# Two u dots of delay for some of VectorE's steps, and none for the rest

## The chip, the cores and the metric

The kernel runs on one core of a Trainium2 chip. A core has five engines that run on their own instruction streams, in order: TensorE (PE), VectorE (DVE), ScalarE (ACT), GpSimd (POOL) and SyncE (SP). They meet through semaphores. The metric is the device time of one execution in microseconds; the time before is the median of three runs.

## The reference, cut to what matters

One layer of a streaming encoder is computed for 1024 prompt tokens and 32 sample tokens that share all weights: projections of `x`, rotary positions, sparse attention that picks its keys by an indexer, gated linear attention, a merge of both branches, a residual sum with layer norm, and then a retrieval over 16384 experts:

```python
def peer(h, w_pq, pk1, pk2, pu, pv):
    q = (h @ w_pq).reshape(n, P_HEADS, 2, P_HALF)
    s1 = jnp.einsum('nhd,hkd->nhk', q[:, :, 0], pk1)
    s2 = jnp.einsum('nhd,hkd->nhk', q[:, :, 1], pk2)
    v1, i1 = lax.top_k(s1, P_TOPK)
    v2, i2 = lax.top_k(s2, P_TOPK)
    ...
    sc, j = lax.top_k(cand, P_TOPK)
    e = jnp.take_along_axis(cidx, j, axis=-1)
    g = jax.nn.softmax(sc, axis=-1)
    ue = pu[e]
    ve = pv[e]
    a = jax.nn.gelu(jnp.einsum('nhkd,nd->nhk', ue, h))
    return jnp.einsum('nhk,nhkd->nd', g * a, ve)
```

Each token fetches 8 x 16 = 128 rows of `pu` and as many of `pv`, each of 1024 float32. A last residual sum and layer norm follow.

## The kernel before, in words

Tokens are cut into nine tiles (eight of 128, one of 32), and the tiles into four sets: tiles 0 and 1, 2 and 3, 4 and 5, and 6 to 8. A set goes through the mixer together (projections, attentions, merge, residual, norm, queries and key rounds); a tile goes through the retrieval alone.

The whole program is one list of steps, the common order (`whole_plan`). Every engine walks this list from front to back and does its own share of each step. Its backbone are nine periods: period p holds the 128 dots `("u", p, k)` of tile p, evenly mixed with the 32 steps `("v", p-1, i)` of the tile before, and beside them, spread by estimated weights, the mixer and the picks of later sets (the side work). Side work runs in periods 0 to 5; periods 6 and 7 have only picks beside them, and period 8 nothing.

- A u dot: POOL fetches one row of `pu` for each of 128 tokens by an indirect DMA into one of six buffers (`u_rows`, 128x1024 float32; it waits until the dot that used the buffer six dots ago is done), and DVE multiplies it by `h1` and sums it (L1739).
- A v step: POOL fetches the rows of `pv` of four tokens into eight buffers (`v_rows`, L811), and PE sums them (L1078).
- `z`: PE projects a block of 128 columns, DVE multiplies it by cosine and sine (rotary products, L1437, L1438), PE joins both (`r`).
- `mg`: for each of eight column blocks f, PE makes two gate products (i = 0, 1, taken off by ACT) and two branch products (i = 2, 3); DVE multiplies the last two by the gates (merge products, L1598) and adds them (L1601).
- `out`: PE multiplies the merged rows by the output weights, DVE adds the residual (L1611, L1614). `ln`: DVE's first layer norm (L420 to L432); PE turns its result (`ht`) for the queries.
- `qy`, `ks`: PE makes a query block and its key scores, ACT copies them (L1328, L1330), DVE takes the best 16 (key rounds, L1630 to L1637). `pick`: DVE's top 16 of the candidates and the look-up of experts.
- `ix`, `rd`, `bias`, `lg`, `fin`: indexer scores, rounds of eight that choose keys, mask, logits (L1573) and division of the sparse attention on DVE. `pre`, `dec`, `c1`, `c2`, `sf`, `ms`: the linear attention.

Weights come block by block over SP's queue into three slots (`w_blocks`). PE's products rotate through five banks (`ring`).

DVE alone doesn't walk the common order as it stands, but the list that `vector_order` makes of it. From the 17th dot of tile 0 on, a step that is no dot is put into `held` with the number `LAG`; each dot that follows lowers the numbers by one and lets out the steps at zero or below; a period's end (`w`, `cols`, `y`) lets out all. With `LAG = 0` the number is looked at only behind the next dot. So every DVE step stands one dot later than in the common order.

Of the kernel before, what the change touches and what calls it, by code (L numbers as in the profile page):

```python
# [59 lines left out]
BATCH = 4  # L60
BANKS = 5
WSLOTS = 3
LAG = 0
SPARE_PE, SPARE_DVE, SHARE_0 = 2.0, 1.6, 0.7


# [368 lines left out]
def vector_order(plan):  # L435


    out, held = [], []
    first = plan.index(("u", 0, PH * PK // 8))
    for i, s in enumerate(plan):  # L440
        if i < first:
            out.append(s)
        elif s[0] == "u":
            out.append(s)
            held = [(x, n - 1) for x, n in held]
            while held and held[0][1] <= 0:
                out.append(held.pop(0)[0])
        elif s[0] in ("w", "cols", "y"):
            out += [x for x, _ in held] + [s]
            held = []  # L450
        else:
            held.append((s, LAG))
    return out + [x for x, _ in held]


def streaming_step(nc, io):
# [78 lines left out]
    with ExitStack() as ctx:  # L535
# [117 lines left out]
        with nc.Block() as block:  # L653
# [766 lines left out]
            def _(dve):  # L1420
# [347 lines left out]
                dve.memset(Sc[:], 0.0).then_inc(const_set, 1)  # L1768
                dve.wait_ge(const_in, 16 * 7)
                for s in vector_order(plan):  # L1770
                    if s[0] == "z":
                        rotary(s, *s[1:])
# [104 lines left out]
```

How the kernel before makes its waits and increments, by code:

```python
    def wait(self):  # L132
        if self.n:
            self.eng.wait_ge(self.sem, self.n)
# [281 lines left out]
def layer_norm(dve, link, x, st, mv, gain, offset, R, root_asked, root_given, nth):  # L416
    for c in range(2):
        link.add(dve.bn_stats(st[0:R, c * 6:c * 6 + 6], x[:, c * 512:(c + 1) * 512]))
    link.wait()
    link.add(dve.bn_aggr(mv[0:R, 0:2], st[0:R, :]))
    link.wait()
    dve.tensor_scalar(mv[0:R, 1:2], mv[0:R, 1:2], EPS, None, ALU.add).then_inc(root_asked, 1)
    dve.wait_ge(root_given, nth + 1)
    link.add(dve.reciprocal(mv[0:R, 1:2], mv[0:R, 1:2]))
    link.wait()
    link.add(dve.tensor_scalar(x, x, mv[0:R, 0:1], mv[0:R, 1:2], ALU.subtract, ALU.mult))
    link.wait()
    link.add(dve.tensor_tensor(x, x, gain[0:R, :], ALU.mult))
    link.wait()
    return dve.tensor_tensor(x, x, offset[0:R, :], ALU.add)
# [228 lines left out]
                def load(n):  # L661
                    s, i = blocks[n]
                    x = n % WSLOTS
                    w = wts[:, x, 0:KD * P].rearrange("p (k n) -> p k n", k=KD)
                    if n >= WSLOTS:
                        sp.wait_ge(ps_ready, block_done(n - WSLOTS))
                        if n - WSLOTS in stored:
                            sp.wait_ge(w_out[x], stored[n - WSLOTS])
                    m = kept_as(n)
                    if m is not None:
                        sp.wait_ge(w_out[m % WSLOTS], stored[m])
                        sp.dma_start(wts[:, x, 0:width_of(n)], packed[m][:, 0:width_of(n)]).then_inc(w_in[x], 16)
                        return
```

## Time and profile before

| | before |
|---|---|
| median of three runs | 4224.35 us (4223.22 to 4230.67) |
| profiled execution | 4229.13 us, its span 4227.3 us |
| PE busy | 2624.5 us (62%) |
| DVE busy | 2565.5 us (61%) |
| POOL busy | 2434.2 us (58%) |
| ACT busy | 502.4 us (12%) |
| bytes over DMA | 1327.20 MB, mean 314 GB/s |

A busy share is a mean over stretches with different limits: periods 0 to 5 with their side work last from 464.6 to 3190.8 us, and the periods behind them have almost none. How a stretch is limited has to be read from its own rows.

### The profile page before, as it was taken

To read this page: it belongs to the slowest core of one execution; us is meant where nothing else is said; L and a number is where in the kernel's file an instruction comes from. 1 tells how busy PE (TensorE), PEld (TensorE's weight loads), DVE (VectorE), ACT (ScalarE), POOL (GpSimd) and SP (SyncE) were. 2 spreads that over 40 slices of the span, in tenths; PEclk is the share of its full clock that TensorE was granted. 3 is DMA by queue.
4 is the path that set the end of the run, shared out by engine and by line. 5 is a ranking of instruction groups with operands and counts; after the bars stand their busy time and mean duration, and the time that the engine had idled before them with its cause. 6 is when DMAs were issued, how large, how long until landed. Compare 5 with 4: busy or idle time off the path is not lost.

```text
span 4227.3 us, 37978 instructions
## 1 busy us (share of the span) xinstructions
PE 2624.5 (62%) x12614; PEld 1582.6 (37%) x12614; DVE 2565.5 (61%) x5983; ACT 502.4 (12%) x1153; POOL 2434.2 (58%) x2187
## 2 busy tenths in 40 slices
PE   8898165598838668888276657798752323233444
PEld 6687144357505334666043334457420000000000
DVE  2214879944796996447949998344796555555211
ACT  2311011220101112201011112210100000000000
POOL 0011344445676665456756766366676777777774
PEclk8698576689958676899676777689875555555665
DMA  6286576789988997799888998599988999999997
GB/s 189 90 270 210 190 238 227 283 292 396 392 322 336 348 364 275 273 403 391 312 308 303 360 332 297 205 343 383 362 338 320 365 352 381 349 356 374 382 371 277
DMA packets 455263, 1327.20 MB, mean 314 GB/s; under 512 B 60304, under 2 KB 144720, under 8 KB 455072
## 3 DMA queue, kind: packets, MB, share of 16 engines
q0 software_dynamic: 314352, 1145.73, 73.0%
q1 hardware_dynamic: 140720, 179.06, 12.4%
q8 instruction: 104, 1.70, 0.2%
q14 instruction: 87, 0.71, 0.0%
HBM read 1280.13 MB, written 44.49 MB: 313 GB/s over the span
## 4 chain that ended last, share of the span: by engine, by line
PE 35%; DVE 24%; POOL 16%; DMA 14%; issue 9%; ACT 2%; SPq 0%; DVEq 0%; POOLq 0%; ACTq 0%
PE ring L842 14%; POOL v_rows L811 9%; DMA v_rows<-in_pv,expert_by_token 9%; PE acc L1078 8%; DVE u_rows L1739 7%; POOL u_rows L801 6%; PE ring L978 4%; PE ring L848 3%; DVE stage L1553 3%; DVE m L1551 2%; DMA u_rows<-in_pu,expert 2%; DMA w_blocks<-packed_weights 2%; PE turns L998 2%; PE ring L988 1%; DVE one_hot L1717 1%
## 5 line engine op out<-in xcount | busy, mean ns | idle before, releaser
L801 POOL DMA_INDIRECT u_rows<-in_pu,expert x1056 | 1225.8, 1161 | 1015.4 <-DVE dots L1739 720.9
L1739 DVE CUSTOM_DVE_ANT_0 u_rows<-u_rows,h 128x1024 f32<-128x1024 f32 x1056 | 1267.5, 1221 | 590.8 <-DMA u_rows<-in_pu,expert 574.9
L1078 PE MATMUL acc<-v_rows,columns 128*32 128x512 f32 x4224 | 810.1, 906 | 985.8 <-DMA v_rows<-in_pv,expert_by_token 980.7
L811 POOL DMA_INDIRECT v_rows<-in_pv,expert_by_token x1056 | 1170.3, 1108 | 360.8 <-issue 297.6
L842 PE MATMUL ring<-xT_sb,w_blocks 128*128 128x256 f32 (+1 forms) x3296 | 828.0, 410 | 66.5 <-DMA w_blocks<-packed_weights 32.2
L842 PEld LDWEIGHTS ring<-xT_sb,w_blocks 128*128 128x128 f32 x3296 | 658.5, 203 | 239.8 <-issue 87.8
L1078 PEld LDWEIGHTS acc<-v_rows,columns 128*32 128x32 f32 x4224 | 160.0, 143 | 1490.9 <-issue 1480.4
L817 POOL DMA_DIRECT2D packed_weights<-w_blocks x71 | 37.9, 534 | 397.9 <-DMA w_blocks<-in_w_in 196.0
L1551 DVE MAX8 m<-stage 128x8 f32<-128x384 f32 (+6 forms) x209 | 182.9, 875 | 1.3
L1553 DVE MATCH_REPLACE8 stage<-m,stage 128x384 f32<-128x384 f32 (+6 forms) x209 | 180.0, 861 | 0.0
L1598 DVE TENSOR_TENSOR stage<-stage,ring 128x256 f32<-128x256 f32 (+1 forms) x64 | 27.4, 429 | 249.6 <-PE ring L842 249.6
L1573 DVE CUSTOM_DVE_ANT_0 stage<-ring,stage 128x128 f32<-128x128 f32 (+8 forms) x72 | 54.1, 752 | 200.1 <-PE ring L978 135.3
L998 PE MATMUL turns<-V,stage 128*128 128x64 f32 x576 | 113.5, 353 | 49.0 <-ACT stage L1269 48.9
L998 PEld LDWEIGHTS turns<-V,stage 128*128 128x128 f32 x576 | 103.0, 263 | 83.2 <-ACT stage L1269 69.1
L848 PE MATMUL ring<-w_blocks,stage 128*128 128x128 f32 (+1 forms) x1152 | 133.0, 276 | 1.0 <-DVE stage L1601 1.0
L848 PEld LDWEIGHTS ring<-w_blocks,stage 128*128 128x128 f32 (+1 forms) x1152 | 128.8, 183 | 11.5 <-issue 6.7
L1630 DVE MAX8 key_top<-key_scores 128x8 f32<-128x128 f32 (+1 forms) x288 | 71.3, 284 | 100.3 <-ACT key_scores L1328 76.9
L925 PE MATMUL ring<-stage 32*128 32x128 f32 x264 | 88.6, 468 | 57.1 <-DVE stage L1447 28.6
L978 PE MATMUL ring<-kT,aqT 64*128 64x512 f32 (+3 forms) x192 | 117.9, 743 | 7.9 <-issue 6.3
L1057 PE MATMUL turns<-ident_sb,expert_f 128*128 128x128 f32 (+1 forms) x9 | 4.1, 458 | 181.1 <-DVE weight L1688 179.3
L1352 ACT COPY columns<-weight_by_token 128x16 f32<-128x16 f32 x66 | 13.4, 217 | 751.7 <-PE acc L1078 751.4
L925 PEld LDWEIGHTS ring<-stage 32*128 32x128 f32 x264 | 55.8, 287 | 96.9 <-PE ring L925 32.2
(199 smaller groups left out, 2638.2 us busy)
## 6 DMA issues: line engine op xcount, KB each, us to landing
w_blocks<-packed_weights SPq DMA_DIRECT2D x162, 512.0 KB, 6.8
packed_weights<-w_blocks POOLq DMA_DIRECT2D x54, 512.0 KB, 4.8
w_blocks<-packed_weights SPq DMA_DIRECT2D x48, 576.0 KB, 7.0
w_blocks<-in_w_in SPq DMA_DIRECT2D x40, 512.0 KB, 5.2
u_rows<-in_pu,expert POOLq DMA_INDIRECT x1056, 6.5
v_rows<-in_pv,expert_by_token POOLq DMA_INDIRECT x1056, 6.5
packed_weights<-w_blocks POOLq DMA_DIRECT2D x16, 576.0 KB, 4.4
w_blocks<-in_w_pq SPq DMA_DIRECT2D x16, 512.0 KB, 3.8
```

What stands on the lines that cost most here:

```text
L801: pool.indirect_dma_start(out=U[:, n % RU, :], out_offset=None, in_=io["pu"], in_offset=bass.IndirectOffsetOnAxis(ap=expert[:, t % 3, k:k ...
L811: pool.indirect_dma_start(out=VR[:, n % RV, :], out_offset=None, in_=io["pv"], in_offset=bass.IndirectOffsetOnAxis(ap=eT[:, t % 4, tk:tk + ...
L842: last = pe.matmul(out[:, 0:N], w[:, kk, :], rhs[:, kk, 0:N], start=(kk == 0), stop=(kk == kn - 1))
L848: last = pe.matmul(out[0:ROWS[t], j * width:(j + 1) * width], lhs[:, kk, loc(t)], w[:, kk, 0:width], start=(kk == 0), stop=(kk == KD - 1))
L925: last = pe.matmul(ps[:, i * P:(i + 1) * P], kl[GC * i:GC * (i + 1), j, :], gv[GC * i:GC * (i + 1), h % 2, j, :], start=True, stop=True)
L978: last = pe.matmul(pairs[0:R, n % 2, a:b], l[base:base + HD, :], keys[base:base + HD, a:b], start=True, stop=True)
L998: last = pe.matmul(po[0:R, m % 2, :], prT[0:b - a, valued[s] % 2, (c % 4) * P:(c % 4) * P + R], vals[0:b - a, c, (h // GROUP) * HD:(h // G ...
L1078: last = pe.matmul(acc[TS * c:TS * (c + 1), half * 512:(half + 1) * 512], cols[:, x, c, a:a + TS], VR[:, n % RV, half * 512:(half + 1) * 5 ...
L1551: mix.add(dve.max(best, x))
L1553: mix.add(dve.match_replace(x, best, x, GONE))
L1630: link.add(dve.max(values(x)[:, lo:lo + 8], work(x)))
L1739: dve.tensor_tensor_reduce(U[:, n % RU, :], U[:, n % RU, :], h1[:, home(t), :], 1.0, 0.0, ALU.mult, ALU.add, dots[:, t % 2, k:k + 1]).then ...
```

## The change

`LAG` becomes 2, and two lists are added. A step of a kind in `LATER` (merge products, residual sums, rotary products, key rounds) is held until two dots have passed. A kind in `NOT_VECTOR` has no work on DVE and is left out of DVE's list. Any other step lets out all that is held, and then stands at its own place in the common order.

```diff
-LAG = 0
+LAG = 2
+LATER = ("mg", "out", "z", "ks")
+NOT_VECTOR = ("load", "gf", "cs", "r", "viw", "kout", "gv", "gr", "tp", "vl", "rows", "ht", "qy", "v", "ystore")
...
         elif s[0] in ("w", "cols", "y"):
             out += [x for x, _ in held] + [s]
             held = []
+        elif s[0] in LATER:
+            held.append((s, LAG))
+        elif s[0] in NOT_VECTOR:
+            continue
         else:
-            held.append((s, LAG))
+            out += [x for x, _ in held] + [s]
+            held = []
     return out + [x for x, _ in held]
```

No instruction is added or removed on any engine, and the orders of PE, ACT, POOL and SP stay as they are.

## Rows read from the trace of the kernel before

**Rows 1.** Windows of periods 1 and 6; columns as in the first line.
```profile
core 0: us, PE busy (x) PEld busy (x) DVE busy (x) ACT busy (x) POOL busy (x), PEclk, DMA share, GB/s
822.80:1296.80 474.00, 342.07 (x1778) 225.28 (x1782) 317.99 (x882) 60.33 (x152) 299.72 (x258) 0.80 0.93 345
...
3190.80:3567.50 376.70, 114.98 (x518) 22.39 (x522) 196.57 (x383) 6.57 (x15) 292.16 (x261) 0.57 0.97 364
```

**Rows 2.** DVE's waits in periods 0 to 5: us in total, times, longest.
```profile
DVE stage L1598 <- PE ring L842: 172.2, 45, 11.5
DVE stage L1573 <- PE ring L978: 112.5, 33, 8.7
DVE stage L1437 <- PE ring L842: 66.3, 24, 9.3
DVE h L1611 <- PE ring L848: 61.9, 23, 5.6
DVE u_rows L1739 <- DMA u_rows<-in_pu,expert: 57.7, 31, 6.2
...
DVE key_top L1630 <- ACT key_scores L1328: 31.9, 16, 5.7
DVE stage L1538 <- ACT ring L1251: 30.7, 4, 18.1
```

**Rows 3.** Windows by stage: merge, residual, key rounds (set 1); linear attention, logits (set 2).
```profile
923.00:1011.00 88.00, 86.33 (x435) 66.47 (x437) 36.17 (x70) 5.49 (x15) 46.59 (x43) 1.00 0.95 364
1011.00:1045.00 34.00, 33.58 (x296) 29.64 (x288) 14.82 (x29) 1.50 (x2) 20.94 (x19) 1.00 1.02 403
...
1074.00:1180.00 106.00, 82.86 (x428) 58.30 (x420) 81.37 (x318) 12.47 (x34) 72.72 (x67) 0.91 1.01 396
...
1363.00:1618.00 255.00, 167.99 (x820) 98.37 (x813) 239.20 (x438) 47.09 (x89) 161.87 (x152) 0.74 0.91 342
1618.00:1741.00 123.00, 103.88 (x426) 60.98 (x424) 48.01 (x107) 32.45 (x82) 56.61 (x55) 0.64 0.68 241
```

**Rows 4.** Windows of set 3's rotary products and of set 2's norms.
```profile
2137.00:2178.00 41.00, 41.00 (x197) 28.45 (x196) 17.56 (x35) 3.16 (x12) 20.54 (x21) 1.00 0.96 368
...
1890.00:1902.00 12.00, 6.07 (x28) 2.25 (x24) 11.12 (x19) 1.37 (x4) 5.45 (x5) 0.70 0.92 354
1902.00:1914.00 12.00, 10.69 (x52) 8.83 (x56) 6.30 (x12) 2.19 (x5) 9.56 (x9) 0.86 0.87 297
```

**Rows 5.** PE's waits from 923 to 1011 us: total, times, longest.
```profile
PE ring L842 <- DMA w_blocks<-packed_weights: 1.7, 3, 0.6
```

**Rows 6.** Timeline of DVE, set 2's last residual sum and first norm.
```profile
1879.15 0.48 DVE L1611 SCALAR_TENSOR_TENSOR h<-h,ring 128x128 f32<-128x128 f32 x2 [2.18 <-PE ring L848]
1879.56 1.22 DVE L1739 CUSTOM_DVE_ANT_0 u_rows<-u_rows,h 128x1024 f32<-128x1024 f32 x1
...
1888.10 1.23 DVE L1739 CUSTOM_DVE_ANT_0 u_rows<-u_rows,h 128x1024 f32<-128x1024 f32 x1 [6.17 <-DMA u_rows<-in_pu,expert]
...
1889.25 1.28 DVE L420 BATCH_NORM_STATS2 ln_st<-h 128x6 f32<-128x512 f32 x2
...
1894.68 1.22 DVE L1739 CUSTOM_DVE_ANT_0 u_rows<-u_rows,h 128x1024 f32<-128x1024 f32 x1
```

**Rows 7.** The same place of set 1.
```profile
1044.61 0.42 DVE L1611 SCALAR_TENSOR_TENSOR h<-h,ring 128x256 f32<-128x256 f32 x1 [0.86 <-PE ring L848]
...
1048.35 1.23 DVE L1739 CUSTOM_DVE_ANT_0 u_rows<-u_rows,h 128x1024 f32<-128x1024 f32 x1 [2.17 <-DMA u_rows<-in_pu,expert]
...
1049.49 1.28 DVE L420 BATCH_NORM_STATS2 ln_st<-h 128x6 f32<-128x512 f32 x2
```

**Rows 8.** The same place of set 3.
```profile
2947.16 0.42 DVE L1611 SCALAR_TENSOR_TENSOR h<-h,ring 128x256 f32<-128x256 f32 x1 [1.59 <-PE ring L848]
...
2948.66 1.22 DVE L1739 CUSTOM_DVE_ANT_0 u_rows<-u_rows,h 128x1024 f32<-128x1024 f32 x1 [0.89 <-DMA u_rows<-in_pu,expert]
...
2951.10 1.28 DVE L420 BATCH_NORM_STATS2 ln_st<-h 128x6 f32<-128x512 f32 x2
```

## The prediction

> **What bounds the kernel now.** I began with the windows by period. Period 1, with side work, takes 474.0 us, period 6, nearly without, 376.7 us [rows 1]. Both fetch as many rows, so side work costs some 97 us per period, and the change can only touch that: in periods 0 to 5, of which the last three periods are no part. Next the waits of VectorE in those periods [rows 2]. Its dots hardly wait for fetched rows (57.7 us over 6 x 128 dots). It waits for products: 172.2 us at merge products, 66.3 at rotary products, 61.9 at residual sums, 31.9 at key rounds (332 us together, all kinds that the change delays), and 112.5 at logits and 30.7 at indexer scores, which it does not delay. So VectorE's own list, busy or waiting, paces the dots there. The third view decides who is late in such a wait: the windows by stage. In merge and residual stretches PE is busy for 86.33 of 88 and 33.58 of 34 us, at a granted clock of 1.00, which is its upper level of 2.4 GHz [rows 3]; in the rotary stretch for 41.00 of 41 [rows 4]. PE waits there only 1.7 us, for weights [rows 5]. PE sets the pace; VectorE is early, and 172.2 us are the time in which it is early. In the linear attention it is the other way round: VectorE is busy for 239.20 of 255 us, PE for 167.99. Key rounds are near both (81.37 and 82.86 of 106), and there the DMA engines are full: share 1.01, 396 GB/s [rows 3].
>
> **The change part by part.** First, what "two dots" is beside. With LAG 0 a step is still let out only behind the next dot, so before, every DVE step stands one dot late. After, the four delayed kinds stand two dots late unless a step of another kind lets them out sooner, and all other kinds stand at their own place. Walking the common order, I count 144 delayed steps with DVE work, of which 126 move by one dot to the rear and 18 don't move; some 480 others move one dot to the front. Nothing is added or removed: no DMA, no wait, no instruction, on any engine. POOL and SP keep their order, but POOL's fetch waits for the dot six before it, so a dot that comes earlier frees it earlier. One dot is 1.15 us from start to start (1888.10 to 1889.25) [rows 6].
>
> *Delayed steps inside their stretch: 0.* All of a stretch shift together, so the sequence dot, dot, merge product repeats as before, and PE, busy for 98% of it, needs the same time [rows 3]. The one dot that VectorE does more ahead of the first wait fills 1.15 us of idle time; it counts only where VectorE is the limit behind the stretch, which the next terms take up. What hides the delay from PE is the ring of five banks: a merge product's bank is wanted again five products later, more than one of the eight column blocks, which take 88 / 8 = 11 us each [rows 3], against 1.15 us. With that cover gone each of the 45 waits would cost PE up to 1.15 us, 52 us. I take 0.
>
> *Norms behind the residual sums: gain.* Here both movements add up: the last residual sum goes one dot back, the norm one forward. Set 2 [rows 6]: the last sum waits 2.18 us for PE, which holds one more dot (1.15). Three dots stand between it and the first norm now, the third waits 6.17 us for its row, and the norm starts at 1889.25. After, one dot stands between. The second norm now starts at 1894.68 plus two dots, 1896.98; after, the first norm runs while the row is on its way, and the second follows two dots that start at 1888.10, so at 1890.40: 6.6 us earlier. Set 1 [rows 7]: the sum waits 0.86; one dot ahead moves it to 1044.9, it ends at 1045.3, and the norm follows at once instead of at 1049.49: 4.2. Set 3 [rows 8]: the dot that comes ahead of the sum has its row only at 2948.66; it is done at 2949.8, the two sums (0.7) end at 2950.5 against 2951.10: 0.6. Gross 11.4 us.
>
> *What of that is kept.* PE turns a norm's result and goes on to the key rounds, so these start earlier. But in set 1 the DMA engines are full in the residual stretch (1.02, 403 GB/s) and in the key rounds (1.01) [rows 3]: work that starts earlier finds its weights later. I keep 0 of 4.2 there. Set 2 leaves 8% of 12 us and 13% of 12 us free between [rows 4], 2.5 us; I keep these 2.5 of 6.6. Set 3: 0.6 of 0.6. Sum 3.1, with bounds 0 and 11.4. The Trainium skill says on its page "DMA: Bandwidth & Descriptors" (Issuing engines are not separate DMA queues) that transfers of all issuing engines run on the same 16 DMA engines and interleave. By that, which these shares agree with, every fetch that is pulled forward into a full stretch takes its time from the weights.
>
> *Other steps one dot earlier, ahead of a PE-bound stretch: gain.* Where VectorE is the limit (linear attention, picks), a step done ahead of a dot instead of behind it lets PE start 1.15 us earlier. Entries of that kind: linear attention to logits and merge in sets 1, 2, 3, so 3 x 1.15 = 3.5. From picks to rotary products it is also 1.15 each, but the indexer scores behind them wait for PE (30.7 us in 4 waits [rows 2]) with one dot fewer done ahead, so it is given back: 0. From key rounds to picks: one dot more is done in a stretch whose DMA is full, and one fewer behind it: one dot of 128x1024 float32 is 524 KB, 1.3 us at 396 GB/s, against 1.15: 0.
>
> *Period ends: gain.* Two periods end inside PE's stretches (merge of set 2, logits of set 3), where all held steps are let out: dots moved there are absorbed by VectorE's idle time, 1.15 each, 2.3 us; bounds 0 and 2.3.
>
> Sum: 3.1 + 3.5 + 2.3 = 8.9, with bounds 0 and 11.4 + 3.5 + 2.3 = 17.2. I take 9. Against its own time the profiled execution would go from 4229.1 to 4220; it is 4.8 us above the median, and the median goes from 4224.35 to 4215. About 0.2%, 8.4 us, is what a measurement of this kernel tells from no change, so this stands right on that edge.
>
> **Rivals.**
>
> *All is hidden (4224).* The DMA engines, or the dots that have to be done anyhow, take back the 9 us: shares of 0.95 to 1.02 from merge to key rounds speak for it [rows 3], the lower shares of 0.91 and 0.68 in linear attention and logits against it. Beside this: the Trainium skill, "DMA: Bandwidth & Descriptors" (Where 436 GB/s comes from), puts the HBM side of one core at about 358 GB/s. By it the merge stretch (364) would be at its ceiling and the sum 0; the residual stretch's 403 GB/s [rows 3] disagrees, so the page adds nothing to this chance.
>
> *The waits really go (4095 to 4190).* If PE were late because VectorE is, each of the 45 + 24 + 23 + 16 = 108 waits [rows 2] would lose 1.15 us, 124 us. PE's 98 to 100% speaks against it. A part is possible through PE's own order: it has v steps between its products, and a dot done sooner frees a fetch sooner; a quarter would be 31 us. It decides if PE has idle time in the merge stretches.
>
> *Slower (4233 to 4260).* Logits and indexer scores lose their filler: VectorE comes to them one dot earlier, and waits for PE with nothing to do. VectorE is busy for only 48.01 of 123 us in the logits stretch [rows 3]. If this costs once for each stretch (four of indexer scores, four of logits) it is 8 x 1.15 = 9 us; if at each of the 37 waits at L1573 and L1538 [rows 2], 43 us. Against it: inside a stretch the sequence only shifts, and the dot is done behind the step instead. It decides where the rows that PE's v steps need come late because the dots do: POOL is then one dot less ahead of such steps.
>
> *Not what it says.* That it delays four kinds is half of it: if the 480 steps that move forward carry the result, delaying alone gives about nothing. This has no time of its own; the terms above are sorted by it.
>
> **How the numbers follow.** Forecast, 3 to 16 us faster, 4208 to 4221: 0.45, of which 0.27 lies beyond 8.4 us. Hidden: 0.20. Waits go: 0.15. Slower: 0.20, nearly all beyond 8.4 us. So faster 0.42, same 0.18 + 0.20 = 0.38, slower 0.20. The range takes in the forecast and the hidden case, the waits' case up to a quarter (4224 - 31 = 4193, widened to 4190), and the slower one to 4238 (9 us and half as much again); beyond lie about 0.08 below and 0.10 above. The forecast's own range is 4208 to 4221.
>
> **What would show it.** In the profile after: VectorE's wait at L1598 within 10 us of 172.2, and PE still busy for 97% or more of merge and residual stretches; set 1's first norm right behind the last residual sum, and the wait of 6.17 us gone; waits at L1573 and L1538 up by no more than 10 us together; period 6 as long as before. The prediction is wrong if merge waits fall by 30 us or more with the time, if PE waits for VectorE's rotary or merge results, or if the waits of logits grow by more than those of the norms' neighbourhood fall.

## The result, and the profile after

| | before | after |
|---|---|---|
| median of four runs each | 4227.51 us | 4185.61 us (4182.81 to 4186.44) |
| ratio, 95% interval | | 0.9897 (0.9882 to 0.9913) |
| profiled execution, its span | 4229.13 us, 4227.3 us | 4186.44 us, 4184.6 us |
| predicted | | 4215 (4190 to 4238) |

The change is worth 1.0%, 42 us where 9 were forecast; a second timing (E5) gives the same ratio. With a fourth run the median before is 4227.51 us and not 4224.35. Sets and dots are counted from 0, so set 1 is tiles 2 and 3. The windows of periods 1 and 6 of the changed kernel, to set beside [rows 1]; columns are those of there:

```profile
813.60:1279.70 466.10, 343.51 (x1774) 226.35 (x1778) 317.96 (x882) 60.43 (x152) 299.71 (x258) 0.80 0.94 352
...
3164.80:3530.70 365.90, 112.59 (x522) 22.52 (x526) 197.10 (x384) 6.57 (x15) 286.07 (x262) 0.60 0.99 375
```

Period 1 is 7.9 us shorter, which is in the range of what was forecast for all periods together. The surprise is period 6: it has no delayed step at all, only picks, and is 10.8 us shorter (E6 shows that about half of this is the change). The merge, residual and key round stretches of set 1 in the changed kernel (first three of [rows 3]):

```profile
912.00:1001.00 89.00, 88.38 (x443) 67.61 (x445) 36.48 (x70) 5.49 (x16) 51.40 (x46) 1.00 1.02 406
1001.00:1035.00 34.00, 34.00 (x304) 29.87 (x300) 14.53 (x29) 1.50 (x2) 21.01 (x20) 1.00 1.03 409
1064.00:1170.00 106.00, 80.90 (x404) 57.01 (x402) 80.76 (x317) 12.40 (x33) 72.77 (x67) 0.87 1.03 407
```

PE is as full as before in windows at the same places. But the DMA engines carry more in the same time: 406 GB/s in the merge stretch against 364, 407 in the key rounds against 396. So these rates were not the most that they can do. VectorE's waits in periods 0 to 5 (line numbers are seven higher than in [rows 2], where the same waits stand):

```profile
DVE stage L1605 <- PE ring L849: 147.5, 42, 9.3
DVE stage L1580 <- PE ring L985: 112.2, 33, 9.4
DVE u_rows L1746 <- DMA u_rows<-in_pu,expert: 76.9, 39, 7.1
DVE h L1618 <- PE ring L855: 59.2, 20, 5.6
DVE stage L1444 <- PE ring L849: 48.5, 21, 6.9
...
DVE stage L1545 <- ACT ring L1258: 34.3, 5, 17.6
```

The merge wait falls by 24.7 us and the rotary wait by 17.8, while the wait for fetched rows grows by 19.2; logits stay (112.2), indexer scores gain 3.6. From totals alone one would credit the merge products. The places say otherwise. Here are the last residual sum and the first norm of sets 2 and 1 on VectorE's timeline, to set beside [rows 6, 7]:

```profile
1864.66 0.48 DVE L1618 SCALAR_TENSOR_TENSOR h<-h,ring 128x128 f32<-128x128 f32 x2
1865.34 1.23 DVE L1746 CUSTOM_DVE_ANT_0 u_rows<-u_rows,h 128x1024 f32<-128x1024 f32 x1 [0.20 <-DMA u_rows<-in_pu,expert]
...
1866.49 1.28 DVE L422 BATCH_NORM_STATS2 ln_st<-h 128x6 f32<-128x512 f32 x2
...
1873.17 1.22 DVE L1746 CUSTOM_DVE_ANT_0 u_rows<-u_rows,h 128x1024 f32<-128x1024 f32 x1 [1.17 <-DMA u_rows<-in_pu,expert]
...
1875.60 1.28 DVE L422 BATCH_NORM_STATS2 ln_st<-h 128x6 f32<-128x512 f32 x2
```

```profile
1034.89 0.42 DVE L1618 SCALAR_TENSOR_TENSOR h<-h,ring 128x256 f32<-128x256 f32 x1 [0.86 <-PE ring L855]
1035.34 1.29 DVE L422 BATCH_NORM_STATS2 ln_st<-h 128x6 f32<-128x512 f32 x2
```

The wait of 6.17 us in front of set 2's norm is a wait of 1.17 behind it: the norm runs while the row is on its way. In set 1 the norm follows the sum at once. From the start of the last residual sum to VectorE's first key round, all three sets are shorter, by 12.2 us together (start times of both, from the traces; for sets 2 and 3 of the sum's second part; the kernels E1 and E7 are explained below):

```
                 set 1   set 2   set 3
before            29.5    34.6    47.1 us
after             25.6    31.5    41.9
E7, norms alone   29.7    31.4    41.9
E1, delay alone   25.9    34.3    45.1
```

The norms alone give what sets 2 and 3 gain, and nothing in set 1. Set 1's gain is there with the delay alone, 3.6 of its 3.9 us. The reason stands on PE's timeline: ahead of its first turn of the norm's result, PE has a v step, and this waits for its rows. Before, in E7, in E1 and after:

```profile
1058.84 3.64 PE L1078 MATMUL acc<-v_rows,columns 128*32 128x512 f32 x16 [10.46 <-DMA v_rows<-in_pv,expert_by_token]
```
```profile
1055.66 3.64 PE L1087 MATMUL acc<-v_rows,columns 128*32 128x512 f32 x16 [9.18 <-DMA v_rows<-in_pv,expert_by_token]
```
```profile
1050.26 3.64 PE L1084 MATMUL acc<-v_rows,columns 128*32 128x512 f32 x16 [8.22 <-DMA v_rows<-in_pv,expert_by_token]
```
```profile
1045.03 3.64 PE L1085 MATMUL acc<-v_rows,columns 128*32 128x512 f32 x16 [8.32 <-DMA v_rows<-in_pv,expert_by_token]
```

Behind the start of set 1's last sum this is 14.2 us before and 14.5 in E7, but 10.0 in E1 and 10.1 after. An earlier norm is no use there while the rows come late; with all four kinds delayed they come 4 us sooner (in E14, without the sums, still at 14.3).

Of the 42.7 us between the two profiles, 9.6 must be set aside. Up to the first dot both kernels have the same order on every engine; yet the profiled executions need 464.6 and 455.0 us for it. Over all profiles of this study, all with that same order, it is 453 to 465 us, so a single profile is not good to better than some 10 us, and verdicts below go by the timed runs.

### The profile page after: what moved, and what is told of

Same layout as the page of the kernel before. It is cut to its first block, busy times and chain, and to the rows that moved or that the text cites. A ratio compares the mean times of both kernels' runs of the same rounds, so it can differ in the third digit from the quotient of the medians.

```text
span 4184.6 us, 37978 instructions
## 1 busy us (share of the span) xinstructions
PE 2625.4 (63%) x12614; PEld 1586.6 (38%) x12614; DVE 2566.2 (61%) x5983; ACT 502.3 (12%) x1153; POOL 2439.2 (58%) x2187
## 4 chain that ended last, share of the span: by engine, by line
PE 34%; DVE 25%; POOL 16%; DMA 14%; issue 9%; ACT 2%; SPq 0%; DVEq 0%; POOLq 0%; ACTq 0%
PE ring L849 12%; POOL v_rows L818 9%; DMA v_rows<-in_pv,expert_by_token 9%; PE acc L1085 8%; DVE u_rows L1746 8%; POOL u_rows L808 6%; PE ring L985 4%; PE ring L855 4%; DVE stage L1560 3%; DVE m L1558 3%; DMA u_rows<-in_pu,expert 2%; PE turns L1005 2%; DMA w_blocks<-packed_weights 2%; PE ring L995 1%; DVE one_hot L1724 1%
## 5 line engine op out<-in xcount | busy, mean ns | idle before, releaser
L1359 ACT COPY columns<-weight_by_token 128x16 f32<-128x16 f32 x66 | 13.4, 217 | 744.6 <-PE acc L1085 744.3
```

## The experiments

Medians are of the timed runs of a kernel and of the kernel before on the same chip; all ratios are with their 95% interval. E1 to E3, E10 and E12 vary the rule for all steps, E5 repeats the change, and the others move steps of a few kinds alone or leave these out (E14). Period lengths, from the first dot of one tile to that of the next, from the profiles:

```
period               0      1      2      3      4      5      6      7
before            358.2  474.0  488.6  471.6  477.5  456.2  376.7  370.9 us
E4, last picks    358.2  477.5  492.4  474.0  479.4  458.4  360.1  367.1
E6, two picks     358.5  476.6  493.3  470.2  480.0  457.9  363.8  365.4
E8, merge only    358.8  477.4  493.4  473.3  479.5  455.9  371.9  376.5
E1, delay only    358.6  467.3  492.6  464.4  478.9  453.7  371.4  371.6
E7, norms         358.4  474.8  491.7  468.2  481.6  454.4  369.7  372.9
after             358.6  466.1  489.6  467.2  479.2  449.1  365.9  368.0
E5, after again   359.3  467.1  492.8  466.6  476.6  449.0  364.6  368.1
```

The first four kernels have the same order in periods 0 to 5, but for the merge products of E8. They agree within 5 us in each period, and before's profile is the shortest of them in periods 1, 2 and 4. Against the mean of the other three the changed kernel is 11 us shorter in period 1, 8 in period 5, 5 in period 3, 3 in period 2, and as long in period 4.

**E1, the delay alone.**
```diff
-            out += [x for x, _ in held] + [s]
-            held = []
+            held = [(x, min(n, 1)) for x, n in held] + [(s, 1)]
```


> Only the four kinds (merge products, residual sums, rotary products, key rounds) go from one dot late to two; every other step stays one dot late as before. Theory A, order: the gain is made in periods 0 to 5 by moving steps, and the norms' own place counts as much as the delay; then delaying alone gives 4 to 10 us in periods 0 to 5, 4217 to 4224 in all. Theory B, delay alone: the delayed kinds carry the whole gain, about 4186. Theory C, transfers: 26 of the 42 us lie before the first moved step (9.6) or in periods 6 to 8 (16.7), where hardly a step is moved; if some other difference of the build or the run made transfers faster, the stretch ahead of the first u dot will be either 455 or 464 us here, with no tie to what was moved.

Measured: 4211.55 beside 4223.76, 0.9965 (0.9950 to 0.9981). Some 12 to 15 us by medians and by the ratio, about a third of the gain and more than the 4 to 10 expected; the delay alone is not the whole.

**E2, the other steps' own place alone.**
```diff
-LAG = 2
+LAG = 1
```


> All other kinds stand at their own place as in the changed kernel; the four delayed kinds stay one dot late as before. Theory A: norms one dot earlier and steps ahead of PE's stretches earlier, 6 to 12 us in periods 0 to 5, 4215 to 4221. Theory B: about 4227 or slower (logits lose their filler). Theory C: the start at 455 or 464 us by chance; if periods 6 to 8 are 16 us shorter here too, their picks' place may be the cause.

Measured: 4191.99, 0.9937 (0.9913 to 0.9961). The larger part, 27 to 32 us, is made by the steps that are not in `LATER` and move forward. Together with E1 this is about the whole. The six runs spread from 4188 to 4218.

**E3, nothing held.** A delayed kind is appended at once.
```diff
         elif s[0] in LATER:
-            held.append((s, LAG))
+            out.append(s)
```


> No step is held: all stand at their place in the common order. Theory A: the ends of stretches lose what the delay gave, while the norms still start one dot earlier: periods 0 to 5 within 8 us of before, 4219 to 4235. Theory B: slower than before by 10 us or more, as the waits at merge products grow by a dot each. Theory C: the start and periods 6 to 8 again differ without a tie to the order.

Measured: 4210.58, 0.9968 (0.9954 to 0.9982). Faster than before, against theories A and B; but by medians 19 us slower than E2. So if the four kinds move forward too, more than half of E2's gain is lost.

**E4, the picks behind period 5 alone.** All of them stand in periods 6 and 7.
```diff
+        elif i > plan.index(("w", 5)):
+            out += [x for x, _ in held] + [s]
+            held = []
         else:
             held.append((s, LAG))
```


> The kernel before, with the picks of periods 6 to 8 alone moved one dot forward to their own place. If their place makes the 16.7 us of periods 6 to 8 (theories A and B allow it), 4211; periods 0 to 5 and the start as before. Theory C: 4227, or a shorter start as well, though not one step ahead of period 6 is moved.

Measured: 4212.6, 0.9974 (0.9961 to 0.9986): 11 us from 20 steps in periods that the prediction left out. Theory C falls for the end of the kernel; for the start it stands (458.7 us here, with no step moved ahead of period 6).

**E5, the changed kernel again.** 

> The changed kernel once more, timed on the same chip as the three beside it. If delay (15 us by E1), own place in periods 0 to 5 (27 by E2 less 11) and the last picks (11 by E4) add up: 4181 to 4190. If the first timing was lucky in its start (455 us ahead of the first dot, with others at 458 to 465 for the same order there): 4190 to 4200.

Measured: 4182.87 beside 4226.20, 0.9897 (0.9881 to 0.9914).

**E6, two steps.** As E4, for `("pick", 7, 0)` and `("pick", 8, 0)` alone.

> The kernel before with two steps moved one dot forward: the first pick part of tiles 7 and 8. Theory D, the waiting dot: each stands behind a dot that waits some 5 us for its row, because GpSimd has just fetched four rows for TensorE; in front of it the part is hidden in that wait, and GpSimd's own stall of 5.6 us behind the part goes. Then 5.5 us each in periods 6 and 7, 11 in all: 4213, as E4. Rival: the other 18 pick steps that E4 moved share the gain, or it is spread over the period: 4218 to 4224.

Measured: 4215.01 beside 4226.20, 0.9978 (0.9967 to 0.9989): 9 to 11 us, so these two steps are all of E4, as far as the intervals tell. The traces agree: the 16 dots from dot 768, with tile 7's part among them, take 46.6 and 46.9 us in E4 and E6, and 51.0 to 52.5 in the six kernels with the old place; those from dot 896, with tile 8's, 41.0 and 41.4 against 44.8 to 47.4. Before's period 6 of 376.7 us is the longest of these six (369.7 to 376.7), so some 5 of its 10.8 us are this step and the rest is a matter of single profiles. Before the change GpSimd's fetches look like this around the step (timeline of the kernel before, 3231 to 3241 us being the pick part on VectorE):

```profile
3230.00 1.23 DVE L1739 CUSTOM_DVE_ANT_0 u_rows<-u_rows,h 128x1024 f32<-128x1024 f32 x1 [5.18 <-DMA u_rows<-in_pu,expert]
...
3231.15 0.29 DVE L1651 CAST one_hot<-key_at 128x256 f32<-128x256 uint32 x1
```

```profile
3232.34 0.95 POOL L811 DMA_INDIRECT v_rows<-in_pv,expert_by_token  x1 [0.30 <-PE acc L1078]
3233.59 0.94 POOL L801 DMA_INDIRECT u_rows<-in_pu,expert  x1 [0.30 <-issue]
3234.84 0.94 POOL L801 DMA_INDIRECT u_rows<-in_pu,expert  x1 [0.30 <-issue]
3236.08 0.94 POOL L801 DMA_INDIRECT u_rows<-in_pu,expert  x1 [0.31 <-issue]
3242.57 1.68 POOL L801 DMA_INDIRECT u_rows<-in_pu,expert  x1 [5.56 <-DVE dots L1739]
3244.56 1.99 POOL L811 DMA_INDIRECT v_rows<-in_pv,expert_by_token  x1 [0.30 <-issue]
```

GpSimd fetches four u rows, then four v rows. The first dot of a round waits 5.18 us, because four v fetches stand ahead of its own. The pick part of 10 us begins behind this dot; GpSimd gets three fetches further, and the fourth needs the dot behind the part: 5.56 us in which nothing is fetched, in periods that are paced by fetches. In the changed kernel the part begins in front of the waiting dot, and the stall is 0.60:

```profile
3198.08 0.29 DVE L1658 CAST one_hot<-key_at 128x256 f32<-128x256 uint32 x1
```

```profile
3205.48 0.94 POOL L818 DMA_INDIRECT v_rows<-in_pv,expert_by_token  x1 [0.30 <-PE acc L1085]
3206.72 0.94 POOL L808 DMA_INDIRECT u_rows<-in_pu,expert  x1 [0.30 <-issue]
3207.96 0.93 POOL L808 DMA_INDIRECT u_rows<-in_pu,expert  x1 [0.30 <-issue]
3209.50 1.68 POOL L808 DMA_INDIRECT u_rows<-in_pu,expert  x1 [0.60 <-DVE dots L1746]
```

**E7, norms.** Only `out` is in `LATER`, `ln` lets out and stands at its place, all others as in E1.
```diff
-LATER = ("mg", "out", "z", "ks")
+LATER = ("out",)
...
+        elif s[0] == "ln":
+            out += [x for x, _ in held] + [s]
+            held = []
         else:
-            out += [x for x, _ in held] + [s]
-            held = []
+            held = [(x, min(n, 1)) for x, n in held] + [(s, 1)]
```


> The kernel before with the first norms at their own place and the residual sums two dots late; nothing else. My prediction: 3.1 us kept of 11.4, so 4221. Theory D: the norm of set 2 goes in front of a dot that waits 6.2 us for its row, and keeps what it wins: 5 to 11 us, 4213 to 4219. In the windows of 16 dots, the one that begins with dot 416 should be about 5 us shorter.

Measured: 4213.64 beside 4226.20, 0.9962 (0.9946 to 0.9978); the runs spread from 4189 to 4224. 13 to 16 us from 26 moved steps, with an interval of 9 to 23, so more than the 3.1 that the prediction kept. The 16 dots from dot 416, where set 2's norms stand, take 50.9 us, against 52.1 to 55.4 in the six kernels with the old norms and sums: 1 to 5 shorter. The profile, which is of the slowest of the nine runs, shows 8 us up to the first key rounds (0, 3.2 and 5.2 by sets, table above). Where the rest of the timed gain lies is open.

**E8, merge products alone.** As E1, with `LATER = ("mg",)`.

> The kernel before with the merge products alone two dots late. My prediction: PE sets the pace in the merge stretches, so 0 to 3 us: 4221 to 4224, and the wait at the merge products falls by some 1 us for each stretch and block group at most, with no time gained for it. Rival B: the 172 us of waits go by a dot each, 20 us or more: 4204 or less.

Measured: 4230.12 beside 4226.20, 1.0010 (0.9998 to 1.0022). No gain. Its waits in periods 0 to 5:

```profile
DVE stage L1604 <- PE ring L848: 153.9, 42, 10.4
DVE stage L1579 <- PE ring L984: 117.2, 34, 9.4
DVE u_rows L1745 <- DMA u_rows<-in_pu,expert: 71.1, 36, 7.2
```

18.3 us of the merge wait are gone and 13.4 of wait for rows have come, and the time stands. This is the same shift as in the changed kernel: a wait that became shorter and was worth nothing. In E4, E6, E7 and E9, with the old place of the merge products, this wait is 174.7 to 176.4 us.

**E9, picks of periods 0 to 5 alone.** As E4, with `s[0] == "pick"` ahead of `("w", 5)`.

> The kernel before with the picks of periods 0 to 5 alone one dot forward, to their own place. My prediction: 0 net behind the key rounds. Theory D: the first part of tile 3's pick then stands in front of dot 242, which waits 3.1 us for its row in the kernel before, so the stretch of its look-ups shrinks from 49 to 46 us; the other picks shift by one dot, 1.15 us or nothing. In all 2 to 6 us: 4220 to 4224.

Measured: 4219.92 beside 4226.97, 0.9982 (0.9965 to 0.9999): about 7 us, at the edge of what can be told. The 16 dots from dot 240, with the first part of tile 3's pick among them, take 61.6 us, against 64.6 to 64.9 in the four kernels before, E4, E6 and E8. There the part stood behind a dot that waited for its row:

```profile
1237.74 1.23 DVE L1739 CUSTOM_DVE_ANT_0 u_rows<-u_rows,h 128x1024 f32<-128x1024 f32 x1 [3.11 <-DMA u_rows<-in_pu,expert]
```

Of these 3 us, 1 is given back in the 16 dots behind.

**E11, the two picks the other way.** As E6, with `held.append((s, 2))`.

> The kernel before with the first pick part of tiles 7 and 8 one dot further back instead of forward (E6). Theory D: what counts is the side of the waiting dot on which they stand; they stay behind it, so it costs no more than one dot each, 0 to 2.5 us: 4224 to 4229, against the 11 us that the step forward gave. Rival, every dot counts alike: 5.5 us each the other way, 4236.

Measured: 4217.98 beside 4226.97, 0.9984 (0.9966 to 1.0001). No loss, rather a gain, which neither theory expected. GpSimd's wait for dots in periods 6 and 7, before, in E6 and in E11:

```profile
POOL u_rows L801 <- DVE dots L1739: 11.0, 2, 5.6
```
```profile
POOL u_rows L804 <- DVE dots L1742: 1.8, 1, 1.8
```
```profile
POOL u_rows L803 <- DVE dots L1741: 0.6, 1, 0.6
```

Periods 6 and 7 together take 726.2 us in E11, 729.2 in E6, and 741.7 to 748.4 in the six kernels whose last picks stand as before. So the waiting dot is not the heart of it. One dot later, the dot that the fourth u fetch needs is done before the part begins; GpSimd then issues all four u fetches and the four v fetches behind them in the part's time. What costs is a long step between the third and the fourth dot that a round of fetches hangs on.

**E10 and E12, three and four dots.** `LAG = 3` and `LAG = 4`.

> The changed kernel with the four kinds three dots late. If the delay gained by dots done in PE's idle time, a third dot gives some 1 us at each of the places behind key rounds and residual sums, 4176 to 4183; if what it gave came from where norms and picks stand against the waiting dots, nothing more: 4181 to 4187. If steps behind a dot that waits for its row make PE late: 4190.

> The changed kernel with the four kinds four dots late, a whole round of the fetches. As for three dots, with more key rounds let out early by the picks: 4174 to 4190; a sign that the delay is overdone is a wait of PE or ScalarE for these steps and a time above that of three dots.

Measured: 4189.89, 0.9915 (0.9889 to 0.9940), and 4206.92, 0.9953 (0.9935 to 0.9971). Of none to four dots, two has the lowest ratio, though that of three is hardly apart from it. With four, periods 1 and 2 grow to 480.6 and 496.1 us. The merge wait goes on falling, to 135.7 us with three dots and 116.4 with four, while VectorE's wait for fetched rows grows to 98.7 and 139.6 (76.9 with two): again one wait turns into another. Whether this is all that costs the time is open.

**E13 and E14, two halves.** E13 is E7 with the picks at their own place too (`s[0] in ("ln", "pick")`). E14 is the changed kernel with `out`, `ln`, `pick` and `e` one dot late as before, and lets out at all other steps.

> The kernel before with the norms and all picks at their own place and the residual sums two dots late (103 of the some 600 steps that the change moves). Theory D, waiting dots: by E7 (13 us), E6 (11) and E9 (some 6) these make 30 of the 42 us: 4192 to 4200. If these parts overlap or were luck of single runs: 4205 or more. If they carry all: 4184.

> The complement: norms, picks and residual sums as in the kernel before, all else as in the changed kernel. Theory D: 8 to 14 us are left for it, 4212 to 4219. If what is left of the 42 us is an effect of all parts together, about 4226. If the delay of merge, rotary and key rounds or the linear attention's earlier place is the main part: 4200 or less.

Measured: E13 4193.49 beside 4224.13, 0.9935 (0.9917 to 0.9952); E14 4212.63, 0.9979 (0.9964 to 0.9993). By medians 31 and 12 us, 42 together. Norms and picks, with the residual sums, make three quarters; and VectorE's merge wait in E13 is 175.3 us, as long as ever.

## Why the prediction was wrong

**What held.** PE sets the pace of the merge stretches: E8 shows that their delay is worth nothing, E13 gains 31 us with this wait untouched, and the wait of 172.2 us was never to be had. So "the waits really go" falls by its mechanism, though the measured time lies in its range. One thing named beside it, that a dot done sooner frees a fetch sooner, fits set 1, where the v rows come 4 us earlier with the delay. The waits at logits and indexer scores grow by 3.3 us together in the two rows that the prediction went by, and by 10.7 with the other rows of these lines; the slower rival falls. Most of the gain is made by steps that move forward, as the last rival supposed, though delaying alone is not nothing (E1). Two of the signs named failed: the merge wait fell by 24.7 us and not by less than 10, and period 6 did not stay as long as it was. The rivals' outer ends, 4095 and 4260, do not come out of their own terms, which give 4100 and 4267.

**"What of that is kept" failed, by its size for set 3.** It kept 0, 2.5 and 0.6 us, 3.1 together; E7 gives 13 to 16 us, of which its trace shows 8 in these places: 0, 3.2 and 5.2. So the first two sets came about as forecast. In set 1 the norm starts 4.4 us earlier and nothing is kept, but what PE waits for there are rows of `pv`, not weights. In set 3 the working went only as far as the first of three norms (0.6). The third one starts 16.9 us behind the last sum in E7, against 21.7 before, and these 4.8 us reach the key rounds. That the gross of 11.4 us comes near the 12.2 of the changed kernel is luck: 4.2, 6.6 and 0.6 became 3.9, 3.1 and 5.2, and the 3.9 come with the delay.

**The reading of full DMA engines.** A share of 1.01 at 396 GB/s, with 0.95 at 364 in the stretch around it, was read as a ceiling. It was none: the same windows carry 406 and 407 GB/s in the changed kernel. But this is no work of the norms. In E7 and in E14, windows at the same distance from set 1's last sum show the old rates with the norms alone, and the new ones without them:

```profile
918.00:1007.00 89.00, 87.61 (x439) 67.95 (x441) 36.12 (x70) 5.64 (x16) 46.35 (x42) 1.00 0.95 363
1070.00:1176.00 106.00, 84.15 (x433) 58.99 (x431) 79.30 (x305) 13.11 (x35) 67.31 (x63) 0.89 1.00 387
```
```profile
916.00:1005.00 89.00, 88.01 (x440) 68.04 (x442) 34.86 (x67) 5.87 (x16) 50.99 (x45) 1.00 1.02 405
1068.00:1174.00 106.00, 83.76 (x433) 57.77 (x431) 80.44 (x311) 13.14 (x35) 77.58 (x70) 0.91 1.02 402
```

What the higher rate is worth was not measured by itself.

**"From key rounds to picks: 0" failed.** The same reading set this to nothing: a dot more among the key rounds was to cost what a dot fewer behind them gives. E9 gives about 7 us (0 to 15 by the interval) for the picks of periods 0 to 5, and E13 holds these beside the gains of E6 and E7. Some 2 us of it are seen at tile 3, where the pick part now covers the wait for a row; that the rest is one dot fewer in a stretch where VectorE is the limit is argued, not shown. The dot more among the key rounds comes with their delay, which E9 does not have; its cost was not measured by itself.

**"The last three periods are no part" failed.** They were dismissed for having almost no side work. The two first parts of their picks, 10 us each, stood where they stalled GpSimd for 5.6 us each; E6 moves these two steps and gains 9 to 11 us. The prediction had seen a long step that runs while a row is on its way, at the norm of set 2, and did not look for long steps beside the fetches elsewhere.

**Entries and period ends**, 3.5 and 2.3 us, were not measured alone. E14, with all steps but norms, picks and residual sums, gives 9 to 12 us, where 5.8 were forecast for these; which of the terms carries it is open. So is what makes up E1's 12 to 15 us beyond set 1's 3.6. The 9.6 us ahead of the first dot are a spread between executions, as the profiles of the same order show, and not the change.

## What to carry to other kernels

In a list that one engine works in order, look for the long steps first, and for what the fetching engine can still issue while each of them runs: here, with six buffers and rounds of four and four fetches, one dot forward was worth 5 us a step, and one dot back perhaps as much. A total of waits says little about what moving them is worth; the engine at the other end decides, and a wait that shrinks can come back as another. An earlier result is worth nothing if the engine that takes it up still waits for something else, so follow it to the next engine. And before a DMA share near 1 is taken for a ceiling, compare the rate behind it with the highest in the trace: here 364 to 396 GB/s were taken for full beside 403 in the next stretch [rows 3].

## What the runs showed of the hardware that was not expected

A fetch instruction took 0.94 us on GpSimd in most of the rows above, and 1.68 to 1.99 in those at 3242.57 and 3244.56, where dots run beside it. So did one in the trace before at 466.94 us, 1.64, beside the 128x800 products and sums of a look-up. Not every fetch beside a dot is longer; one of 0.94 us stands in E11 at 3249.06 us. At a DMA share of 1.02 to 1.03 this core carried 402 to 409 GB/s in the windows above and in [rows 3].
